# The first query slab, its norm and its expert search taken one token tile at a time

## The diff under test

The first query slab is computed in two passes of 128 tokens, tile 0 first: its norm quarters, transposes, query matmuls, scores and search are ahead of those of tile 1. The low parts of tile 1's transposed rows are taken after the search of head 0 tile 0. The scores of tile 1 of heads 0 and 1 are copied to `late_scores`, and their searches move to step 7 (before the dot products 3 and 6). The search of head 1 tile 0 moves from before dot product 4 of step 0 to before dot product 8. GpSimd makes the low weight parts of slabs 1 and 2 inside step 0, between gathers 4 to 7 and 10 to 13, and the `peer_u` gathers 0 to 3 of step 1 wait on an earlier dot product of step 0. The core of the diff:

```diff
+        late_scores = mem_a[:, 7680:8192].rearrange("p (a b) -> p a b", a=4)
...
-            return TURN_H1 + 2 * q + t
+            return TURN_H1 + 4 * t + q
...
-            with pool.Fori(S_ADD, S_WQ + 2) as s:
+            with pool.Fori(S_ADD, S_WQ + 1) as s:
...
+                    if isinstance(s, int) and s == 0:
+                        if 4 <= k < 4 + UNITS:
+                            low_parts(S_WQ + 1, (k - 4,))
+                        if 10 <= k < 10 + UNITS:
+                            low_parts(S_WQ + 2, (k - 10,))
+                    elif scores and 4 <= k < 4 + UNITS:
...
+                        if isinstance(s, int) and s == 1 and k < UB:
+                            pool.wait_ge(u_used, TOPK - NF + k + 1)
+                        else:
+                            pool.wait_ge(u_used, s * TOPK + (k - UB + 1))
...
-            def turn_quarter(q):
-                for t in range(NT):
-                    turn(turn_h1(t, q), [rows[:, t, (4 * q + r) * P:(4 * q + r + 1) * P] for r in range(4)],
-                         [(ln_done, 4 * LN_H1 + 2 * q + t + 1)])
-
-
-            turn_quarter(0)
+            def turn_quarter(t, q):
+                turn(turn_h1(t, q), [rows[:, t, (4 * q + r) * P:(4 * q + r + 1) * P] for r in range(4)],
+                     [(ln_done, turn_h1(t, q) - TURN_H1 + 4 * LN_H1 + 1)])
+
+            def first_queries(t):
+                act_t = split(h_split, t * P, (t + 1) * P)
+                turn_quarter(t, 0)
+                for q in range(UNITS):
+                    if q + 1 < UNITS:
+                        turn_quarter(t, q + 1)
+                    pe.wait_ge(turned_hi, turn_h1(t, q) + 1)
+                    pe.wait_ge(turned_lo, WITH_LO.index(turn_h1(t, q)) + 1)
+                    low_done(pe, S_WQ, q, "late")
+                    for u in range(2):
+                        for k in range(q * KU, (q + 1) * KU):
+                            hi, lo = act_t(k)
+                            o = ps[:, u, t * P:(t + 1) * P]
+                            w_hi = whi[q][:, k % KU, u * P:(u + 1) * P]
+                            w_lo = wlo[q][:, k % KU, u * P:(u + 1) * P]
+                            pe.matmul(o, w_hi, hi, start=(k == 0), stop=False)
+                            pe.matmul(o, w_hi, lo, start=False, stop=False)
+                            last = pe.matmul(o, w_lo, hi, start=False, stop=(k == KT - 1))
+                    if t == 1:
+                        last.then_inc(unit_done, 1)
+                if t == 0:
+                    last.then_inc(q_first_done, 1)
+
+            def first_scores(t):
+                for s in range(2):
+                    last = pe.matmul(ps[:, 2, (2 * t + s) * NK:(2 * t + s + 1) * NK],
+                                     qts[0][:, s, t * P:(t + 1) * P], keysT[:, s * PH, :], start=True, stop=True)
+                return last
+
             pe.wait_ge(q_copied, 1)
-            for q in range(UNITS):
-                if q + 1 < UNITS:
-                    turn_quarter(q + 1)
-                pe.wait_ge(turned_hi, turn_h1(NT - 1, q) + 1)
-                pe.wait_ge(turned_lo, WITH_LO.index(turn_h1(NT - 1, q)) + 1)
-                unit(S_WQ, q, 0, h1_act)
-            head_scores(0, 0)
+            first_queries(0)
+            pe.wait_ge(q_first_copied, 1)
+            first_scores(0).then_inc(first_done, 1)
+            first_queries(1)
             pe.wait_ge(q_copied, 2)
+            pe.wait_ge(first_copied, 1)
+            first_scores(1).then_inc(sc_done, 1)
             product(S_WQ + 1, 0, h1_act)
             head_scores(1, 1)
...
-            for q in range(4):
-                for t in range(NT):
+            def h1_copies(t):
+                for q in range(4):
                     i = turn_h1(t, q)
                     turned_copy(i, h_split[:, 0, 4 * q:4 * q + 4, t * P:(t + 1) * P],
                                 bank(i).rearrange("p (a b) -> p a b", a=4))
 
+            h1_copies(0)
+            act.wait_ge(q_first_done, 1)
+            act.activation(qts[0][:, :, 0:P], ps[:, 0:2, 0:P], ACT.Copy).then_inc(q_first_copied, 1)
+            act.wait_ge(first_done, 1)
+            act.activation(scs[0][:, 0:2, :], ps[:, 2, 0:2 * NK].rearrange("p (a b) -> p a b", a=2), ACT.Copy).then_inc(
+                first_copied, 1)
+            h1_copies(1)
...
+            def late_copy(h):
+                act.activation(late_scores[:, 2 * h:2 * h + 2, :],
+                               ps[:, 2 + h, 2 * NK:4 * NK].rearrange("p (a b) -> p a b", a=2), ACT.Copy).then_inc(
+                    sc_copied, 1)
+
             high_parts(S_WQ + 1, (0, 1, 2))
-            q_copy(0, 0)
+            slab_done(act, S_WQ)
+            act.activation(qts[0][:, :, P:2 * P], ps[:, 0:2, P:2 * P], ACT.Copy).then_inc(q_copied, 1)
             high_parts(S_WQ + 1, (3,))
-            sc_copy(0, 0)
+            act.wait_ge(sc_done, 3)
+            late_copy(0)
             q_copy(1, 1)
-            sc_copy(1, 1)
+            act.wait_ge(sc_done, 4)
+            act.activation(scs[1][:, 0:2, :], ps[:, 3, 0:2 * NK].rearrange("p (a b) -> p a b", a=2), ACT.Copy)
+            late_copy(1)
...
                     act.wait_ge(gexp_in, s)
-                    for t in range(NT):
-                        e = gates[:, ds(s + (t * PH - 1), 1), :].rearrange("p a b -> p (a b)")
-                        act.activation(e, e, ACT.Exp)
+                    e = gates[:, ds(s - 1, 1), :].rearrange("p a b -> p (a b)")
+                    act.activation(e, e, ACT.Exp)
+                if isinstance(s, int) and s == PH + 1:
+                    act.wait_ge(gexp_in, PH + 2)
+                    act.activation(gates[:, PH:2 * PH, :], gates[:, PH:2 * PH, :], ACT.Exp)
...
-            def low_quarter(q):
-                for t in range(NT):
-                    turned_low(turn_h1(t, q), q, t * P, (t + 1) * P)
+            def norm_quarter(t, q):
+                c = slice(q * 512, (q + 1) * 512)
+                done(dve.scalar_tensor_tensor(rows[:, t, c], rows[:, t, c], hmv[t][:, 0:1], gain[:, 0, c],
+                                              ALU.subtract, ALU.mult))
+                then()
+                dve.scalar_tensor_tensor(rows[:, t, c], rows[:, t, c], hsd[t][:, 1:2], gain[:, 1, c],
+                                         ALU.mult, ALU.add).then_inc(ln_done, 1)
+
+            def low_quarter(t, q):
+                turned_low(turn_h1(t, q), q, t * P, (t + 1) * P)
 
             for q in range(4):
-                c = slice(q * 512, (q + 1) * 512)
-                for t in range(NT):
-                    done(dve.scalar_tensor_tensor(rows[:, t, c], rows[:, t, c], hmv[t][:, 0:1], gain[:, 0, c],
-                                                  ALU.subtract, ALU.mult))
-                for t in range(NT):
-                    dve.wait_ge(vec_step, count[0] - 1 + t)
-                    dve.scalar_tensor_tensor(rows[:, t, c], rows[:, t, c], hsd[t][:, 1:2], gain[:, 1, c],
-                                             ALU.mult, ALU.add).then_inc(ln_done, 1)
+                norm_quarter(0, q)
                 if q:
-                    low_quarter(q - 1)
-            low_quarter(3)
+                    low_quarter(0, q - 1)
+            norm_quarter(1, 0)
+            low_quarter(0, 3)
+            for q in range(1, 4):
+                norm_quarter(1, q)
...
+                base = (h + (PH if tiles[0] else 0)) * TOPK_STEPS
...
+                if tiles[0]:
+                    def sc(q):
+                        return late_scores[:, 2 * h + q - 2, :]
+                else:
+                    def sc(q):
+                        return scs[j][:, q, :]
+                if isinstance(h, int) and h == 0 and not tiles[0]:
+                    dve.wait_ge(first_copied, 1)
+                else:
+                    dve.wait_ge(sc_copied, h + 3)
...
             dve.memset(idx[:, NT * PH:, :], 0)
             find_experts(0, 0, [0])
+            dve.wait_ge(topk_done, 3)
             dve.tensor_copy(ixu[:, 0, :], idx[:, 0, :]).then_inc(ix_staged, 1)
-            find_experts(0, 0, [1])
+            for q in range(4):
+                low_quarter(1, q)
...
-                    if k == 4 and tile_v is None:
+                    if k == 8 and tile_v is None:
                         find_experts(1, 1, [0])
-                    if k == 2 and isinstance(s, int) and s == 1:
-                        find_experts(1, 1, [1])
+                    if isinstance(s, int) and s == PH - 1 and k in (3, 6):
+                        find_experts(k // 3 - 1, k // 3 - 1, [1])
                     if k == 6 and finds and tile_v is not None:
                         find_experts(s + 1, 1 - par)
                     if k == 5 and isinstance(s, int) and s == PH + 1:
                         finish(0)
-                    if k == (UB if tile_v is None else 9) and tile_u is not None:
-
-                        if finds and tile_v is not None:
```

(34 more changed lines are left out.)

## The program it belongs to

```python
def peer(xf, peer_wq, peer_keys, peer_u, peer_v):
    q = (xf @ peer_wq).reshape(T, PEER_HEADS, 2, PEER_DKEY // 2)          # 8 heads, 2 x 128
    s = jnp.einsum('thsk,shnk->thsn', q, peer_keys)                       # 128 keys per half
    top_s, top_i = lax.top_k(s, PEER_TOPK)                                # 16 of 128, per half
    cand_s = top_s[:, :, 0, :, None] + top_s[:, :, 1, None, :]
    cand_i = top_i[:, :, 0, :, None] * PEER_NKEYS + top_i[:, :, 1, None, :]
    best_s, best_j = lax.top_k(cand_s.reshape(T, PEER_HEADS, 256), PEER_TOPK)
    idx = jnp.take_along_axis(cand_i.reshape(T, PEER_HEADS, 256), best_j, axis=-1)
    gate = jax.nn.softmax(best_s, axis=-1)
    # for each token and each of its 8 x 16 experts:
    act = gelu(sum_d xf[t, d] * peer_u[idx][d]) * gate
    out[t] += act * peer_v[idx]                                           # rows of 2048 floats
```

## The kernel as it stood

| | before |
|---|---|
| median of 3 runs | 2534.18 us |
| the profiled execution | 2545.54 us |
| its span in the profile | 2543.6 us |
| TensorE busy | 2098.7 us (83%) |
| VectorE busy | 1368.3 us (54%) |
| GpSimd busy | 1388.6 us (55%) |
| ScalarE busy | 792.6 us (31%) |
| gathers (the software DMA queue) | 585.14 MB |
| chain of waits: DMA, TensorE, issue, GpSimd, VectorE | 44%, 16%, 14%, 12%, 8% |

### Its profile

The page is one execution under the profiler, slowest core; times in us unless marked ns, Lnnn a source line. Parts: engine busy times, 40 slices in busy tenths (PEclk is TensorE's granted clock), DMA queues, the critical chain, the costliest instruction groups (busy, mean ns, idle before and its releaser), DMA issues.

```text
span 2543.6 us, 32835 instructions
## 1 busy us (share of the span) xinstructions
PE 2098.7 (83%) x11162; PEld 1495.9 (59%) x11162; DVE 1368.3 (54%) x2201; ACT 792.6 (31%) x1058; POOL 1388.6 (55%) x882
## 2 busy tenths in 40 slices
PE   5989999999899999984678878876777777777776
PEld 4889989998899999984334434422233322323222
DVE  6376676666542222248856746755445444444444
ACT  4556666666356554342011011011100100001000
POOL 2445555455689888756656565644444434333432
PEclk9999999999899999997889989999999999999999
DMA  8888888888656665637999999999999999999997
GB/s 239 205 222 208 224 209 220 223 214 223 183 177 186 186 186 183 218 125 297 359 395 377 387 409 368 390 421 376 422 421 422 422 421 421 422 422 422 422 422 292
DMA packets 295308, 784.77 MB, mean 309 GB/s; under 512 B 16484, under 2 KB 215860, under 8 KB 228660
## 3 DMA queue, kind: packets, MB, share of 16 engines
q0 software_dynamic: 86976, 585.14, 61.6%
q1 hardware_dynamic: 208260, 198.72, 25.2%
HBM read 733.47 MB, written 2.10 MB: 289 GB/s over the span
## 4 chain that ended last, share of the span: by engine, by line
DMA 44%; PE 16%; issue 14%; POOL 12%; DVE 8%; ACT 5%; POOLq 0%; SPq 0%; DVEq 0%; ACTq 0%
DMA mem_b<-in_peer_v,route 20%; POOL wlo L410 10%; DMA gain<-in_peer_u,route 9%; PE ps L741 8%; DMA wlo<-raw_all 7%; DMA raw_all<-in_w_in 6%; PE ps L499 2%; PE ps L501 2%; PE ps L500 2%; ACT whi L772 1%; ACT wlo L774 1%; POOL mem_b L433 1%; DMA mem_a<-in_peer_u,route 1%; DVE gain L1560 1%; DVE mem_a L1469 1%
## 5 line engine op out<-in xcount | busy, mean ns | idle before, releaser
L741 PE MATMUL ps<-mem_b,rinv 128*128 128x512 f32 x1920 | 916.3, 624 | 330.0 <-DMA mem_b<-in_peer_v,route 241.2
L741 PEld LDWEIGHTS ps<-mem_b,rinv 128*128 128x128 f32 x1920 | 361.2, 197 | 866.8 <-issue 474.5
L410 POOL TENSOR_TENSOR wlo<-raw_all,whi 128x1024 fp32r<-128x1024 f32 x264 | 705.4, 2678 | 165.6 <-ACT whi L772 164.9
L499 PE MATMUL ps<-h_split,whi 128*128 128x272 f32 (+1 forms) x2064 | 608.6, 295 | 43.2 <-DMA wlo<-raw_all 24.3
L501 PE MATMUL ps<-h_split,wlo 128*128 128x272 f32 (+1 forms) x2064 | 593.4, 288 | 0.0
L500 PE MATMUL ps<-h_split,whi 128*128 128x272 f32 (+1 forms) x2064 | 592.3, 287 | 0.0
L433 POOL DMA_INDIRECT mem_b<-in_peer_v,route x248 | 277.5, 1119 | 499.1 <-PE ps L741 435.8
L772 ACT ACTIVATE whi<-raw_all 128x1024 fp32r<-128x1024 f32 x356 | 374.6, 1057 | 486.9 <-PE ps L501 348.7
L1560 DVE CUSTOM_DVE_ANT_0 gain<-gain,rows 128x2048 f32<-128x2048 f32 x120 | 284.7, 2373 | 272.1 <-DMA gain<-in_peer_u,route 263.8
L499 PEld LDWEIGHTS ps<-h_split,whi 128*128 128x128 f32 x2064 | 394.3, 191 | 61.9 <-issue 27.1
L500 PEld LDWEIGHTS ps<-h_split,whi 128*128 128x128 f32 x2064 | 394.0, 191 | 5.1 <-issue 4.8
(11 more groups left out here) (253 smaller groups left out, 2030.4 us busy)
## 6 DMA issues: line engine op xcount, KB each, us to landing
raw_all<-in_w_in SPq DMA_DIRECT2D x196, 512.0 KB, 4.7
wlo<-raw_all POOLq DMA_DIRECT2D x92, 512.0 KB, 5.4
raw_all<-in_w_in SPq DMA_DIRECT2D x64, 256.0 KB, 4.7
raw_all<-in_ssd_out SPq DMA_DIRECT2D x32, 512.0 KB, 3.4
raw_all<-in_cf_out SPq DMA_DIRECT2D x32, 512.0 KB, 3.4
raw_all<-in_w_o SPq DMA_DIRECT2D x32, 512.0 KB, 3.5
raw_all<-in_peer_wq SPq DMA_DIRECT2D x32, 512.0 KB, 14.9
mem_b<-in_peer_v,route POOLq DMA_INDIRECT x248, 15.2
```

The lines of the kernel that those rows point to most:

```text
L410: pool.tensor_tensor(wlo[q][:, :, :], raw[q][:, :, :], f32(whi[q][:, :, :]), ALU.subtract).then_inc(lo_ready[q], 1)
L499: pe.matmul(o, w_hi, hi, start=(k == 0), stop=False)
L741: last = pe.matmul(v_bank(tile_v, c), diag[b], vbuf[b][:, c * 512:(c + 1) * 512], start=False, stop=False, skip_group_check=True)
```

## A guess before measuring

From the first gather on, the kernel was taken to be bound by the gathers, with DMA at 422 GB/s. Gains of 6 and 12 us less 2 us paid back made 16 us: 2518 us, range 2504 to 2531.

## Measured

The edit cost 0.51% of the run time.

The changed kernel took 2553.96 us (median of 17 runs, 2537.77 to 2570.53); the kernel before, over 17 runs of its own, took 2543.03 us (2529.55 to 2553.1). The ratio of the mean times is 1.0051 with a 95% interval of 1.0029 to 1.0074: about 13 us slower (the two medians are 10.9 us apart), where 16 us less was forecast.

What follows compares the result with a forecast made beforehand.

Steps and rivals of the forecast that it cites:

- The start: Ahead of the first gather: computing tile 0 first takes half the norm and matmul columns off its path, 6 us earlier.
- The filling: First 71 us of gathers: without tile 1's search ahead of the first dot product, buffers come free sooner, 12 us gained.
- Step 7 gets two searches: In step 7: two moved single-tile searches of 11 us mostly hide behind queued gathers, 2 us lost.
- The way to the other side: Strongest slower case: 128-column matmuls cost as much as 256, first gather 4 us later, 2550 us; no chance of its own.
- third part: In step 7, in the slower case of 2550 us: the two moved searches lose 7 us each.

## Afterwards

### Why the prediction was wrong

The main cause of the 13 us is that TensorE's clock stayed low in a pass that was no shorter than the slab it came from. The matmuls of 128 columns, over one token tile, started 0.213 us apart, as matmuls of 256 columns do at the same clock, and the granted clock stayed at 0.50 (1.2 GHz) for all 22 us of the pass, where in the kernel before it was 1.00 from 1132 us on, 2 us behind the slab's first matmul. Doubling the columns of both passes, with as many matmuls and half of the results thrown away in the first, let the clock rise: the ratio to the kernel before went from 1.0051 to 1.0007 and 1.0017, the first gather from 40.6 to 32.4 us after the norm's start (35.3 in the kernel before), and the average lag over gathers 32 to 112 from 14.3 to 3.8 and 4.4 us. So the low clock is about 9 to 11 of the 13 us.

- **The start, booked at 6 us earlier because half of the norm and half of the matmul columns leave the path to the first gather.** This is the step that failed first. The first gather came 5.3 us later. The norm's half did leave the path, but the number of matmuls stayed at 96 and each cost as much as a wide one: 0.213 us at 1.2 GHz, and 0.111 against 0.12 us at 2.4 GHz in a slab halved for the purpose. The prediction counted columns; the traces count matmuls. Even where the clock rose, with both passes wide, the first gather came only 2.9 us earlier than in the kernel before. The section "Wait — 56ns, not 53.3ns?" of TensorE: Matmul & The Clock Gate in the Trainium skill gives 106.7 ns at 1.2 GHz and 55.6 ns at 2.4 GHz from start to start for 128 columns. The traces here have twice both, 213 and 111 ns, for these operands, each with its own weight load; the measurement decides.
- **The clock** was in no term of the sum. The section "What's actually happening" of TensorE: Matmul & The Clock Gate in the Trainium skill says that activity releases the throttle. The traces agree for matmuls of 256 columns, under which the clock rose from 0.50 to 1.00, and not for those of 128: in the change it stayed at 0.50 although TensorE was busy in 22.00 of 22.00 us. In a slab of 128 columns that began at 1.00 it stayed there.
- **The filling, booked at 12 us because VectorE no longer searches ahead of its first dot product.** This failed too, and by itself. With the searches alone moved (tile 1's of heads 0 and 1 to step 7, head 1's of tile 0 behind the eighth dot product) and the first slab as before, the kernel took 0.9992 of the time before (0.997 to 1.0014). The first dot product came 12 us earlier, but the first eight lost that again, 6.6 us by running against GpSimd's subtractions and 5.2 us by waiting for gathers to land, and the last of step 0 ended at the same 99.9 us. In the kernel before, the search had stood in that time. In the change the first dot product was not even earlier (54.4 us against 53.1): VectorE waited 11.6 us for tile 1's transposed rows, which come out of TensorE's slow second pass.
- **Not in the sum:** tile 1's pass, slab 1's high parts and eight subtractions of GpSimd, where there were four, now fall into step 0. From the first to the last dot product of step 0 the change needs 64.4 us (1177.79 to 1242.17) where 46.8 were needed (1175.89 to 1222.66). Four dot products of 3.9 to 5.0 us instead of 2.3 make 8.7 us of this, waits for landings 5.9, a slower search 2.8. The kernel before with GpSimd's subtractions alone moved in this way ended step 0 5.9 us later and gave a ratio of 1.0022 (0.9996 to 1.0047), which does not exclude that the whole time is unchanged. How the rest of the loss splits between these collisions and tile 1's late pass stays open.
- **Step 7 gets two searches, booked at 2 us lost.** The size was right. From gather 208 to gather 256, step 7 and the 16 gathers behind it, the change takes 121.9 us and the kernel before 119.6. Over all traces the three kernels without these searches take 118.8 us on average and the five traces with them 120.6.
- **The way to the other side** that was named, matmuls of 128 columns as long as those of 256 and a time of 2550 us, 16 us more than before, is what happened in its first part, the first gather 5.3 instead of 4 us later. Its filling part, a gain of only 2 us, is what the searches moved alone gave (gather 112 went out 1.9 us earlier). Its third part did not come: the two searches lost about 2 us together, not 14. That its 16 us more came near the measured 13 is luck in part, since it left out the clock and the collisions and had the searches too dear. The prediction gave it no chance of its own, and the range of 2504 to 2531 us left it out.

### What to carry to other kernels

Before a matmul is cut along its moving columns to get one part sooner, measure what the half costs: here it cost the whole, and started at half clock it stayed there. Work taken off an engine gains nothing where the work behind it must then wait for a transfer or collide with a neighbour: here 12 us of an earlier start were gone eight dot products later. And work of GpSimd moved beside VectorE's two-input operations is paid for by both. When two kernels differ by half a per cent, the starts of numbered gathers counted from a common point show where they part sooner than the total does, to within a few us.

### What the runs showed of the hardware

- Matmuls of 128 and of 256 columns of these 4-byte operands start at the same distance at a granted clock of 0.50 (0.213 us), and at nearly the same at 1.00 (0.111 and 0.12 us).
- TensorE can be busy for 22 us at a granted clock of 0.50 without the clock rising, and for 21.5 us with the same kind of matmul at 1.00 without its falling. With 256 columns in the same places it rose from 0.50 to 1.00 within the pass, in both traces.
- VectorE's dot product, 2.28 us alone, took 3.4 to 5.0 us when it started beside a GpSimd subtraction or just ahead of one, and single operations of the search, 0.17 to 0.43 us alone, took up to 3.2 us. Issued during a dot product, the subtraction took 3.6 to 4.1 instead of 2.4 us, and issuing a gather 2.8 instead of 0.94 us.
- The part of the kernel ahead of the norm, the same code in all but one of these kernels, ended between 1122.81 and 1134.42 us in their profiled executions. A part of the spread of the totals comes from there.
